# The first eight weight units of the own-token stage loaded one by one, four of them split early, and the summed rows rounded one by one in other buffers

## What was changed

The ring's slots are shifted by four (`slot_of`), so that units 0 to 3 take the four slots whose staged rows are done with earliest. These four are loaded without the wait for the last staged rows, and are split ahead of the own keys; units 4 to 7 are loaded one after another, paced by a new semaphore that TensorE raises as it goes through the own keys. The high part of `GT` moves to a buffer that is free one block earlier, the low part to the place of the key weights; the eight low parts are made between the last sums and the next units' low parts, and TensorE waits for each where it uses it and no longer for all eight together.

```diff
-        GT_hi = sb("GT_hi", X, [P, KD, QK], F32R)
-        GT_lo = sb("GT_lo", X + 16 * KB, [P, KD, QK], F32R)
+        GT_hi = sb("GT_hi", X + 16 * KB, [P, KD, QK], F32R)
+        GT_lo = sb("GT_lo", WK, [P, KD, QK], F32R)
...
+        own_steps = sem("own_steps")
...
+        def slot_of(u):
+
+            return (u + 4) % RING
...
             def load_unit(u):
                 if u >= RING:
                     sp.wait_ge(unit_used, used(u - RING))
-                sp.dma_start(ring_raw[u % RING][:, :], unit_source(u)).then_inc(raw_loaded[u % RING], 16)
+                sp.dma_start(ring_raw[slot_of(u)][:, :], unit_source(u)).then_inc(raw_loaded[slot_of(u)], 16)
...
             sp.dma_start(future[:, :, :], future_mask).then_inc(future_loaded, 16)
+            for u in range(4):
+                load_unit(u)
+            sp.wait_ge(border_done, 1)
+            load_unit(4)
+            sp.wait_ge(own_steps, 3)
+            load_unit(5)
             sp.wait_ge(x_lo_done, NT * PAIRS)
-            for u in range(RING):
-                load_unit(u)
+            sp.wait_ge(own_steps, 8)
+            load_unit(6)
+            sp.wait_ge(own_steps, 11)
+            load_unit(7)
...
                 for k in range(first, end):
                     ins = key_rows(p, i, k)
+                    if p == PAIRS and k < KD - 1:
+                        ins.then_inc(own_steps, 1)
...
             pe.wait_ge(g_added, KD * PAIRS)
-            pe.wait_ge(GT_lo_done, KD)
             for half in range(2):
                 if half == 1:
                     pe.wait_ge(own_q_done, 2 * NT)
                 for k in range(KD):
                     def state_rows(w_hi, w_lo):
 
+                        if half == 0:
+                            pe.wait_ge(GT_lo_done, k + 1)
                         for m in range(2):
...
@@ ScalarE
-            unit_parts(0, 2)
+            unit_parts(0, 4)
             act.wait_ge(key_lo_done, 2 * PAIRS)
...
-            unit_parts(2, RING)
-            act.wait_ge(g_done, KD * PAIRS)
+            unit_parts(4, RING)
+            act.wait_ge(g_done, KD * (PAIRS - 1))
             for k in range(KD):
                 act.wait_ge(g_added, KD * (PAIRS - 1) + k + 1)
                 hi(GT_hi[:, k, :], GT[:, k, :]).then_inc(GT_hi_done, 1)
...
@@ VectorE
             dve.wait_ge(key_hi_done, 2 * PAIRS)
-            unit_parts(0, 2)
+            unit_parts(0, 4)
...
+            def sums_lo(k):
+                dve.wait_ge(GT_hi_done, k + 1)
+                lo(GT_lo[:, k, :], GT[:, k, :], GT_hi[:, k, :]).then_inc(GT_lo_done, 1)
+
+            unit_parts(4, 5)
             own_keys(0)
+            unit_parts(5, 7)
             add_outer(PAIRS - 1, 0)
             add_outer(PAIRS - 1, 1)
             own_keys(1)
-            for c in range(2, KD):
+            add_outer(PAIRS - 1, 2)
+            unit_parts(7, RING)
+            for c in range(3, KD):
                 add_outer(PAIRS - 1, c)
-                unit_parts(c, c + 1)
-            for k in range(KD):
-                dve.wait_ge(GT_hi_done, k + 1)
-                lo(GT_lo[:, k, :], GT[:, k, :], GT_hi[:, k, :]).then_inc(GT_lo_done, 1)
-            unit_parts(RING, RING + 4)
+                if c >= 5:
+                    sums_lo(c - 5)
+            unit_parts(RING, RING + 1)
+            sums_lo(3)
+            unit_parts(RING + 1, RING + 2)
+            sums_lo(4)
+            unit_parts(RING + 2, RING + 3)
+            sums_lo(5)
+            unit_parts(RING + 3, RING + 4)
+            sums_lo(6)
+            sums_lo(7)
```

More of the change, by code:

```diff
@@ L519, in unit @@
                 pe.wait_ge(unit_hi, u + 1)
-                w_hi, w_lo = ring_hi[u % RING][:, :], ring_lo[u % RING][:, :]
+                w_hi, w_lo = ring_hi[slot_of(u)][:, :], ring_lo[slot_of(u)][:, :]
                 for t in range(NT):
@@ L684, in _ @@
                 for u in range(UNITS - APART, UNITS):
-                    k, w_hi, w_lo = u - DOWN - KH, ring_hi[u % RING][:, cols], ring_lo[u % RING][:, cols]
+                    k, w_hi, w_lo = u - DOWN - KH, ring_hi[slot_of(u)][:, cols], ring_lo[slot_of(u)][:, cols]
                     pe.wait_ge(unit_hi, u + 1)
@@ L786, in unit_parts @@
                 for u in range(first, end):
-                    act.wait_ge(raw_loaded[u % RING], 16 * (u // RING + 1))
+                    slot = slot_of(u)
+                    act.wait_ge(raw_loaded[slot], 16 * (u // RING + 1))
                     by = unit_gain(u)
                     if by is None:
-                        hi(ring_hi[u % RING][:, :], ring_raw[u % RING][:, :]).then_inc(unit_hi, 1)
+                        hi(ring_hi[slot][:, :], ring_raw[slot][:, :]).then_inc(unit_hi, 1)
                     else:
-                        act.activation(ring_hi[u % RING][:, :], ring_raw[u % RING][:, :], ACT.Copy, scale=by)\
+                        act.activation(ring_hi[slot][:, :], ring_raw[slot][:, :], ACT.Copy, scale=by)\
                             .then_inc(unit_hi, 1)
@@ L1174, in unit_parts @@
                     dve.wait_ge(unit_hi, u + 1)
-                    slot = u % RING
+                    slot = slot_of(u)
                     by = unit_gain(u)
```

## The computation

```python
def gla_mixer(h, w_in, w_a2, b_a, norm_g, w_out):
    proj = h @ w_in                       # q, k, v, r, a_low
    q, k, v, r, a_low = jnp.split(proj, [qk, 2 * qk, 2 * qk + vd, 2 * qk + 2 * vd], axis=-1)
    log_a = jax.nn.log_sigmoid((a_low @ w_a2 + b_a).astype(f32)) / GLA_TAU
    ...
    lc = jnp.cumsum(chunks(log_a, GLA_DK), axis=2)      # chunks of 64 tokens
    lend = lc[:, :, -1:]
    ...
    d_state = jnp.einsum('bcshd,bcshv->bchdv', k * jnp.exp(lend - lc), v)

    def step(s, inp):
        g, ds = inp
        return g[..., None] * s + ds, s

    _, s_prev = lax.scan(step, s0, (jnp.moveaxis(g_chunk, 1, 0), jnp.moveaxis(d_state, 1, 0)))
    ...
    o = o + jnp.einsum('bclhd,bchdv->bclhv', q_fwd, s_prev)
    o = rmsnorm(o.reshape(bsz, seq, GLA_HEADS, GLA_DV), norm_g.reshape(GLA_HEADS, GLA_DV))
    o = o.reshape(bsz, seq, vd) * jax.nn.silu(r.astype(f32))
    return (o @ w_out).astype(h.dtype)
```

## Baseline

| | |
|---|---|
| time, median of 3 runs | 540.87 us (540.05 to 542.26) |
| span of the profiled execution, slowest core | 538.6 us |
| spans of the eight cores | 535.9 to 538.6 us |
| TensorE matmul busy | 523.8 us, 97% |
| VectorE busy | 326.0 us, 61% |
| ScalarE busy | 277.1 us, 51% |
| share of the chain that ended last | PE 91%, DMA 3%, DVE 3%, ACT 1% |
| mean granted TensorE clock, each core | 0.933 to 0.937 |

### Its profile

One profiled execution on the slowest core, in us unless ns is written; L12 is line 12 of the kernel. 1 busy time (PEld: TensorE's weight loads), 2 busy tenths in 40 slices (PEclk: granted clock), 3 DMA queues, 4 the chain that ended last, 5 costly groups with the idle time before them and its releaser, 6 DMA issues.

```text
span 538.6 us, 6346 instructions; the slowest of 8 cores (535.9 to 538.6 us)
## 1 busy us (share of the span) xinstructions
PE 523.8 (97%) x2380; PEld 437.8 (81%) x2380; DVE 326.0 (61%) x543; ACT 277.1 (51%) x460; POOL 26.9 (5%) x27
## 2 busy tenths in 40 slices
PE   6999999999999999999999999999999999999994
PEld 4777888888888888888988888888888888888884
DVE  3879848484848564844444464665666656665554
ACT  3679654636363533533344544655655556554642
POOL 1301110101010100000000000000000000000001
PEclk8899999999999998888888888889999999999998
DMA  7953013122121032343352256556666666667762
GB/s 204 323 158 125 33 42 115 61 97 80 77 99 68 0 84 74 83 133 99 97 136 80 71 146 189 163 156 175 187 188 185 184 187 184 180 189 193 192 164 79
DMA packets 32926, 71.08 MB, mean 132 GB/s; under 512 B 3488, under 2 KB 3744, under 8 KB 32000
## 3 DMA queue, kind: packets, MB, share of 16 engines
q1 hardware_dynamic: 32752, 70.41, 45.1%
q10 hardware_dynamic: 144, 0.26, 0.1%
HBM read 69.61 MB, written 1.05 MB: 131 GB/s over the span
## 4 chain that ended last, share of the span: by engine, by line
PE 91%; DMA 3%; DVE 3%; ACT 1%; issue 0%; SPq 0%; ACTq 0%
PE ps L523 16%; PE ps L522 16%; PE ps L526 16%; PE ps L355 11%; PE ps L357 11%; PE ps L356 11%; DMA wk_raw<-w_qk 2%; DMA xT_raw<-xT 1%; PE ps L655 1%; PE ps L368 1%; PE ps L375 1%; PE ps L424 1%; PE ps L425 1%; PE ps L543 1%; PE ps L605 1%; PE ps L606 1%
## 5 line engine op out<-in xcount | busy, mean ns | idle before, releaser
L1180 DVE SCALAR_TENSOR_TENSOR ring_lo<-ring_raw,first_in,ring_hi 128x512 fp32r<-128x512 f32 x144 | 101.1, 748 | 27.9 <-ACT ring_hi L792 27.4
L792 ACT ACTIVATE ring_hi<-ring_raw,first_in 128x512 fp32r<-128x512 f32 x144 | 96.1, 718 | 35.1 <-DMA ring_raw<-w_qk 9.2
L522 PE MATMUL ps<-ring_hi,hT_hi 128*128 128x512 f32 x176 | 70.8, 402 | 0.0
L523 PE MATMUL ps<-ring_hi,hT_lo 128*128 128x512 f32 x176 | 69.8, 396 | 0.0
L526 PE MATMUL ps<-ring_lo,hT_hi 128*128 128x512 f32 x176 | 55.3, 396 | 0.0
L355 PE MATMUL ps<-wk_hi,xT_hi 128*128 128x512 f32 x128 | 51.2, 400 | 0.9 <-DVE key L1159 0.8
L356 PE MATMUL ps<-wk_lo,xT_hi 128*128 128x512 f32 x128 | 50.7, 396 | 0.0
L357 PE MATMUL ps<-wk_hi,xT_lo 128*128 128x512 f32 x128 | 50.6, 395 | 0.0
L355 PE MATMUL ps<-key_hi,x_hi 128*128 128x512 f32 x112 | 45.0, 402 | 0.4 <-DVE x_lo L1055 0.4
L356 PE MATMUL ps<-key_lo,x_hi 128*128 128x512 f32 x112 | 44.4, 397 | 0.0
L357 PE MATMUL ps<-key_hi,x_lo 128*128 128x512 f32 x112 | 44.4, 397 | 0.0
(11 more groups left out here) (196 smaller groups left out, 923.7 us busy)
## 6 DMA issues: line engine op xcount, KB each, us to landing
ring_raw<-w_gu SPq DMA_DIRECT2D x88, 256.0 KB, 3.4
ring_raw<-w_down SPq DMA_DIRECT2D x44, 256.0 KB, 3.6
x_stage<-x SPq DMA_DIRECT2D x8, 1024.0 KB, 9.3
ring_raw<-w_vr SPq DMA_DIRECT2D x32, 256.0 KB, 2.7
xT_raw<-xT SPq DMA_DIRECT2D x7, 1024.0 KB, 7.2
ring_raw<-w_out SPq DMA_DIRECT2D x16, 256.0 KB, 2.8
wk_raw<-w_qk SPq DMA_DIRECT2D x4, 512.0 KB, 10.2
ring_raw<-w_qk SPq DMA_DIRECT2D x8, 256.0 KB, 6.4
```

The costliest lines, as they stand in the source:

```text
L522: pe.matmul(ps[:, banks[t], :], l_hi[:, k, tok(t)], w_hi, start=first, stop=False)
L523: pe.matmul(ps[:, banks[t], :], l_lo[:, k, tok(t)], w_hi, start=False, stop=False)
L792: act.activation(ring_hi[u % RING][:, :], ring_raw[u % RING][:, :], ACT.Copy, scale=by)\
L1180: dve.scalar_tensor_tensor(out=ring_lo[slot][:, :], in0=ring_raw[slot][:, :], scalar=by, in1=ring_hi[slot][:, :].bitcast(F32), op0=ALU.mul ...
```

## On the chip

Change in run time: -3.7%.

| | before | after |
|---|---|---|
| time, median | 541.57 us (4 runs; 540.05 to 542.26, and one of 588.02) | 521.13 us (4 runs; 520.81 to 521.28, and one of 539.75) |
| ratio of the undisturbed runs | | 0.9633, 95% interval 0.9598 to 0.9668 |
| span of the profiled execution, slowest core | 538.6 us | 518.9 us |
| TensorE matmul busy | 523.8 us (97%) | 504.2 us (97%) |
| mean granted clock of the cores | 0.933 to 0.937 | 0.987 to 0.994 |

What follows compares the result with a forecast made beforehand. TensorE, busy throughout where the change acts, sets the pace: 0 us gained, 0 to 0.5 us added for new waits and a counter, the clock's stretch as before; so no change, 540.7 us, range 536.5 to 543.8 us.

Steps and rivals of the forecast that it cites:

- nothing is gained on TensorE's path: Own keys, last sums and queries: TensorE is busy throughout, so earlier loading, pacing and row-by-row waiting take 0 us off.
- ScalarE's wait of 8.58 us: Ahead of the splits: ScalarE idle until unit 0 had landed; the change shortens this wait, 0 us off the path.
- VectorE's of 3.83 us: VectorE's idle time after unit 0 had landed; the change shortens this wait, 0 us off the path.
- the summed rows are ready some 8 us early: Last low part made from 225.0 us in 0.68 us; TensorE first loads one at 233.6 us.
- The estimate of up to 0.5 us for the new waits: Debit side: eight short waits of TensorE and a counter, put at 0 to 0.5 us.
- I expect the same stretch as before: Clock from about 203 to 360 us: falls from 1.00 to about 0.81 again, since heavy loading alone doesn't hold it down.
- the vanishing of the fall: Clock stretch behind the eight loads: smoothing the burst spares it altogether, some 30 us off, chance 3 in 100.
- 157 us times 0.19: Clock stretch to 360 us: the most its vanishing could take off, some 30 us.

## Afterwards

### Why the prediction was wrong

The forecast was 540.7 us, no change; it became 521.13 us, and the undisturbed runs are 3.67% shorter than those of the kernel before.

**The cause of the measured outcome is TensorE's granted clock, not the schedule.** In the profiled execution of the kernel before it fell to 0.81 of 2.4 GHz, which lies between its levels of 1.2 and 2.4 GHz, on all eight cores between 201 and 204 us, at the end of the burst of eight loads, and stayed there 159 us (core 0). In the kernel after it was 1.00 throughout that time. A matmul of 512 columns started every 0.262 us in place of every 0.226 us, which makes 21 us out of 159; the spans differ by 19.7 us and TensorE's busy time by 19.6 us. The Trainium skill, page "TensorE: Matmul & The Clock Gate", section on the HAM clock gate, tells of a peak-current limiter that takes a whole die to 13/16 of 2.4 GHz when three of its cores run dense matmuls, and holds it while the load lasts; by that rule both kernels would sit at 0.81 alike. The traces agree on the level, and differ in the rest: all eight cores of the kernel after ran dense matmuls at 1.00 from 196 us on, in other executions the fall took single pairs of cores and not whole dies, and in the kernel before it ended after 159 us with TensorE as busy as before.

**The step that nothing is gained on TensorE's path was right.** The prediction read from the rows that TensorE waits for nothing between 196 and 232 us, that ScalarE's wait of 8.58 us and VectorE's of 3.83 us lie off its path, and that the summed rows are ready some 8 us early. Cores that kept their clock took 514 to 520 us in the kernel before and in the kernel after, and cores that lost it 537.6 us (median) in both. With the loads paced and nothing else changed, on a chip where the clock holds, the time was 520.82 us beside 520.91 us. The estimate of up to 0.5 us for the new waits didn't show.

**The step that failed is "I expect the same stretch as before".** The prediction saw the clock fall to 0.81 just behind the burst of eight loads (in single microseconds it lies within the last part of it), and saw that the change takes the burst away. It then reasoned that heavy loading doesn't hold the clock down, since a DMA share of 0.65 ran at 0.97 later, and gave the vanishing of the fall 3 chances in 100. That the loading doesn't hold the clock down says nothing on whether a burst sets the fall off. On a chip where the kernel before lost the clock on 94 of 104 pairs of cores, the kernel after lost it on 9 of 32. On another, all eight cores of the kernel before fell in the key projections of the own block, and two of the kernel after. Over three occasions with a profiled execution of each, 10 of 12 pairs of the kernel before fell there, and 1 of 12 of the kernel after. That one fell with its loads paced, and four cores of the kernel before went through the burst at 1.00. So the stretch at 0.81 could not be taken as given, but the burst alone doesn't make it either.

**The size was off as well.** What the vanished fall would give back was put at 157 us times 0.19, some 30 us, the clock's ratio as an upper bound. A start every 0.226 us at 1.00 is 542 clocks of 2.4 GHz, and a start every 0.262 us at 0.81 of that is some 510 clocks: at 1.00 the pace isn't set by the clock alone, so 0.81 costs 13 to 14% of the time and not 19%. The saving was 20 us.

**The gain is one of odds, and it isn't the same on every chip.** On one chip the kernel before hardly ever lost its clock (3 of 76 pairs, 520.91 us), and even with the burst put back into the kernel after none of 40 pairs fell; it took 521.82 us. On another, cores 4 to 7 ran at about 0.90 in both kernels, 29 of 52 pairs fell in the kernel before and 18 of 36 in the kernel after, and the times were 552.47 to 553.88 us in both. On the chip with 94 of 104 the typical time of the kernel after was 539.81 us against 542.11 us, since pairs also fall at a second place, at 220 to 224 us, where the queries start and the ring is loaded anew, and one fallen pair sets the time. The 3.67% is thus what came out where the kernel before took 540 us or more in every run and the kernel after in one of four, not what the change saves in general. How much of it is the change's is open: whether both kernels ran on the same chip there isn't on record, and the kernel before alone took 520.91 us on one chip and 542.11 us on another. Run side by side, on two chips, the medians of the two kernels differed by no more than 0.5%.

**What stays open.** Which part of the change lowers the odds: with the loads paced alone, on a chip where 18 of 44 pairs fell in the kernel before, 13 of 32 fell, the same share. In its trace the fall in the own keys was absent and the one in the queries was there; this would fit the burst as what favours the first, but it is one execution, and there is none of the kernel before on that chip to hold beside it. ScalarE's run of splits, the early splits, the order of the sums and their new buffers were not tried alone. That the fall needs all cores to multiply real rows, as they first do in the own block, is argued and not shown: the kernel before with zeros in the own block of cores 0 to 6 was run twice, on the chip that keeps its clock (520.70 and 566.29 us).

### What to carry to other kernels

Where the clock row of a page shows a long stretch below 1.00 in every core while TensorE is fully busy, take it as a term of the sum in its own right: note what began just ahead of it, price it from the starts of consecutive matmuls at either level, and give its vanishing a real chance if the change touches what began there. When a difference comes as TensorE's own busy time at the same number of matmuls, look at the cores one by one and run both kernels side by side on more than one chip before calling it the change's, and compare how often cores fall as well as the times. Work that is moved ahead of a critical step must also have its data ahead of it, or it stops the engine that the step needs.

### What the runs showed of the hardware

- The fall to 0.81 takes cores in pairs (0 and 1, 2 and 3, 4 and 5, 6 and 7). In the profiled executions of the first measurement, the third and the fourth chip it lasted some 160 us, wherever it began: 203 to 362 us with a fall at the end of the burst, 221 to 382 us with one in the queries.
- Chips differ: of the pairs of the same kernel 3 of 76, 18 of 44 and 94 of 104 fell on three of them. On a further one falls came again and again and were short, 5 to 6 us on cores 0 to 3 and some 15 us on cores 4 to 7 where they were read, and cores 4 to 7 ran at a mean of 0.90 to 0.91.
- All eight cores ran dense float32 matmuls at a clock of 1.00 from 196 to 380 us in the profiled execution of the kernel after that took 518.9 us.
- An idle time of TensorE of 2.2 us was followed by two stretches of 2 us at a mean clock of 0.64 and 0.50.
